# Reordering the gate tiles, the convolution transposes and the first block transpose at the end of the odd layer

**Profiler page.** The page is one execution under the profiler, slowest core; times in us unless marked ns, Lnnn a source line. Parts: engine busy times, 40 slices in busy tenths (PEclk is TensorE's granted clock), DMA queues, the critical chain, the costliest instruction groups (busy, mean ns, idle before and its releaser), DMA issues.

```text
span 1048.7 us, 12550 instructions
## 1 busy us (share of the span) xinstructions
PE 999.3 (95%) x5104; PEld 798.7 (76%) x5104; DVE 576.1 (55%) x764; ACT 400.6 (38%) x644; POOL 63.7 (6%) x53
## 2 busy tenths in 40 slices
PE   2989998999999999999999999989899999999997
PEld 2767776888888888888888878867668886677786
DVE  4436765746642244344334473456654856889963
ACT  3425654076532233134214254333463721222551
POOL 2300212000000000000000000013000100000300
PEclk9989999999999999999999999999999999999999
DMA  6551110234223422233222323222031355755121
GB/s 211 76 139 53 41 41 3 81 120 161 81 81 109 145 109 81 81 106 134 81 81 81 106 95 120 92 81 81 1 139 51 121 167 149 185 136 159 61 81 81
DMA packets 63359, 104.82 MB, mean 100 GB/s; under 512 B 3973, under 2 KB 27398, under 8 KB 63174
## 3 DMA queue, kind: packets, MB, share of 16 engines
q1 hardware_dynamic: 61184, 101.50, 29.5%
q10 hardware_dynamic: 2118, 2.52, 1.8%
HBM read 99.43 MB, written 4.58 MB: 99 GB/s over the span
## 4 chain that ended last, share of the span: by engine, by line
PE 76%; DVE 7%; ACT 2%; issue 2%; DVEq 0%
PE acc L744 22%; PE acc L745 22%; PE acc L746 22%; PE ps L1031 2%; PE psT L903 1%; PE psT L882 1%; DVE wlr L1817 1%; PE psT L1016 1%; DVE psT L2178 1%; PE acc L1005 1%; ACT wh L1417 1%; PE ps L903 1%; DVE rt L1844 0%; ACT lg L1499 0%; DVE ysum L2168 0%
## 5 line engine op out<-in xcount | busy, mean ns | idle before, releaser
L1817 DVE TENSOR_TENSOR wlr<-wl,wh 128x2048 fp32r<-128x2048 f32 (+1 forms) x66 | 145.2, 2204 | 77.6 <-ACT wh L1417 77.6
L744 PE MATMUL acc<-act_hi,wh 128*128 128x512 f32 x464 | 184.9, 398 | 0.3 <-DVE wlr L1817 0.3
L746 PE MATMUL acc<-act_hi,wlr 128*128 128x512 f32 x464 | 181.8, 392 | 0.0
L745 PE MATMUL acc<-act_lo,wh 128*128 128x512 f32 x464 | 181.8, 392 | 0.0
L1417 ACT ACTIVATE wh<-wl 128x2048 fp32r<-128x2048 f32 (+1 forms) x68 | 124.1, 1831 | 58.9 <-DMA wl<-in_w_up_dram 36.4
L744 PE MATMUL acc<-wh,act_hi 128*128 128x512 f32 (+1 forms) x352 | 133.6, 380 | 0.0
L746 PE MATMUL acc<-wh,act_lo 128*128 128x512 f32 (+1 forms) x352 | 130.6, 371 | 0.0
L745 PE MATMUL acc<-wlr,act_hi 128*128 128x512 f32 (+1 forms) x352 | 130.4, 370 | 0.0
L744 PEld LDWEIGHTS acc<-act_hi,wh 128*128 128x128 f32 x464 | 87.8, 189 | 23.2 <-issue 4.2
L746 PEld LDWEIGHTS acc<-act_hi,wlr 128*128 128x128 f32 x464 | 87.7, 189 | 18.7
L745 PEld LDWEIGHTS acc<-act_lo,wh 128*128 128x128 f32 x464 | 87.9, 189 | 17.3
(11 more groups left out here) (232 smaller groups left out, 1346.6 us busy)
## 6 DMA issues: line engine op xcount, KB each, us to landing
wl<-in_w_up_dram SPq DMA_DIRECT2D x16, 1024.0 KB, 6.3
wl<-in_w_down_dram SPq DMA_DIRECT2D x16, 1024.0 KB, 6.4
wl<-in_c_w_in_dram SPq DMA_DIRECT2D x20, 512.0 KB, 4.9
raw<-in_w_in_dram SPq DMA_DIRECT2D x18, 512.0 KB, 5.1
shifted<-glu_dram SPq DMA_DIRECT2D x32, 262.0 KB, 4.7
wl<-in_a_w_in_dram SPq DMA_DIRECT2D x8, 1024.0 KB, 6.2
wl<-in_w_out_dram SPq DMA_DIRECT2D x4, 1024.0 KB, 6.9
wl<-in_ab_w_out_dram SPq DMA_DIRECT2D x4, 1024.0 KB, 8.0
```

Source lines behind the costliest of these rows:

```text
L744: pe.matmul(dst, hi, x_hi, start=first, stop=False)
L745: pe.matmul(dst, hi, x_lo, start=False, stop=False)
L746: return pe.matmul(dst, lo, x_hi, start=False, stop=last)
L1817: dve.tensor_tensor(wlr[slot][:, kk, cols], wl[slot][:, kk, cols], wh[slot][:, kk, cols].bitcast(F32), ALU.subtract).then_inc(wlo_done, 1)
```

**Timings so far.**

| | before |
|---|---|
| median of 3 runs | 1050.63 us (1050.49 to 1051.0) |
| profiled execution, its own time | 1050.49 us |
| its span in the profile | 1048.7 us |
| TensorE (PE) busy | 999.3 us, 95% |
| VectorE (DVE) busy | 576.1 us, 55% |
| ScalarE (ACT) busy | 400.6 us, 38% |
| GpSimd (POOL) busy | 63.7 us, 6% |

**Task.**

```python
def odd_mixer(h, w_in, dw_w, dw_b, ln_g, ln_b, w_out):
    proj = h @ w_in
    a, b, gate = jnp.split(proj, [CONV_WIDTH, 2 * CONV_WIDTH], axis=-1)     # 3 x 1024 columns
    glu = a * jax.nn.sigmoid(b)
    conv = lax.conv_general_dilated(                                       # depthwise, 31 taps, causal
        glu, dw_w.astype(glu.dtype), window_strides=(1,), padding=[(CONV_K - 1, 0)],
        dimension_numbers=('NWC', 'WIO', 'NWC'), feature_group_count=CONV_WIDTH)
    cf = conv.astype(jnp.float32) + dw_b.astype(jnp.float32)
    mu = jnp.mean(cf, axis=-1, keepdims=True)
    var = jnp.mean(jnp.square(cf - mu), axis=-1, keepdims=True)
    cn = (cf - mu) * lax.rsqrt(var + EPS) * ln_g.astype(jnp.float32) + ln_b.astype(jnp.float32)
    y = jax.nn.silu(cn).astype(h.dtype) * jax.nn.silu(gate)
    return y @ w_out
```

**Patch.** On TensorE the two loops over N_GY and N_GZ become one. The transpose of convolution tile 4 stays behind token block 1 of N_GY; that of tile 5 moves from the middle of block 0 of N_GZ to the end of block 3 of N_GY; those of tiles 6 and 7 stay behind blocks 0 and 1 of N_GZ. The transpose of the first normalised block moves from the middle of block 3 of N_GZ to the start of the N_CO0 loop. On ScalarE the load of the exp/ln tables moves ahead of the last `conv_out`, and the gate output of block 3 of N_GZ moves ahead of the hi part of the first transposed block.

```diff
-            for b in range(NBLK):
-                token_tile(N_GY, b, 0)
+            for n in (N_GY, N_GZ):
+                for b in range(NBLK):
+                    token_tile(n, b, 0)
+                    if b == 0:
+                        conv_taps(KT - 2 if n == N_GY else KT - 1)
+                    token_tile(n, b, 1)
+                    if (n, b) in ((N_GY, 1), (N_GY, 3), (N_GZ, 0), (N_GZ, 1)):
+                        turn_conv({(N_GY, 1): 4, (N_GY, 3): 5, (N_GZ, 0): 6, (N_GZ, 1): 7}[n, b])
+            for b in range(NBLK):
                 if b == 0:
-                    conv_taps(KT - 2)
-                token_tile(N_GY, b, 1)
-                if b == 1:
-                    turn_conv(KT - 4)
-            for b in range(NBLK):
-                token_tile(N_GZ, b, 0)
-                if b == 0:
-                    conv_taps(KT - 1)
-                    turn_conv(KT - 3)
-                if b == NBLK - 1:
                     turn_block(3, 0)
-                token_tile(N_GZ, b, 1)
-                if b < 2:
-                    turn_conv(KT - 2 + b)
-            for b in range(NBLK):
                 block_turned(3, b)
                 token_tile(N_CO0, b, 0)
                 if b < NBLK - 1:
@@ -1730,20 +1723,18 @@
             conv_out(6)
             hi(N_CO0, 1)
             gate_out(N_GZ, 1)
+            exp_ln_tables()
             conv_out(KT - 1)
-            exp_ln_tables()
             act.wait_ge(mv_done, NBLK)
             chain.link(act.activation(rst, bnm[:, :, 1], ACT.Ln, bias=eps[:, 0:1], scale=1.0))
             act.activation(rst, rst, ACT.Exp, scale=-0.5).then_inc(rstd_done, 1)
             for b in range(NBLK):
                 act.wait_ge(cn_done, b + 1)
                 act.activation(un[:, b % 2, :], un[:, b % 2, :], ACT.Silu).then_inc(csilu_done, 1)
-                if b == 0:
-                    gate_out(N_GZ, 2)
+                if b < 2:
+                    gate_out(N_GZ, b + 2)
                 if b >= 1:
                     hi_turned(3, b - 1)
-                if b == 1:
-                    gate_out(N_GZ, 3)
             hi(N_CO1, 0)
```

**Forecast.** TensorE was taken to set the time at the odd layer's end; waits of 3.0 - 1.4 + 1.8 = +3.4 us took 1050.6 to 1054.0 us, range 1052.5 to 1055.2 us.

**After the run.** Slower: a run takes 0.76% more time than it did.

| | before | after |
|---|---|---|
| median beside each other, 4 runs each | 1050.56 us (1049.88 to 1051.0) | 1058.33 us (1058.22 to 1058.69) |
| ratio, 95% interval | | 1.0076 (1.0057 to 1.0093) |
| median in a later session, 21 and 10 runs | 1053.44 us (1049.54 to 1055.39) | 1058.41 us (1054.55 to 1060.02) |
| ratio, 95% interval | | 1.0056 (1.0037 to 1.0074) |
| span of the profiled execution | 1048.7 us | 1054.3 us |

What follows compares the result with a forecast made beforehand.

Steps and rivals of the forecast that it cites:

- The cause of the waits: Convolution tile 5's transpose, right behind the last N_GY tile: TensorE stands still for VectorE's sum, about 3.0 us added.
- The wait that goes: Transpose of tile 7: TensorE arrives 3.0 us later, VectorE's sums slip under 1 us, so the 1.38 us wait goes: -1.4 us.
- The wait for the split of the first block: First normalised block's transpose after all N_GZ: TensorE stands through hand-over, ScalarE's copy and part of VectorE's subtraction, about 1.8 us.
- The table load: Ahead of the last convolution copy: adds 1.28 us to a side chain still ahead of TensorE, so costs nothing.
- Sum of the waits: Odd layer's end: 3.0 - 1.4 + 1.8 = +3.4 us, slower by 0.32%.
- a wait was priced at its length only: Odd layer's end: the forecast added new waits and subtracted removed ones by length, 3.0, -1.4 and 1.8 us.
- the time before was taken as one number: Whole kernel: the forecast started from 1050.6 us and added 3.4 us to reach 1054.0 us.

Runs made afterwards that it cites:

- run 51: Not a label but a count: the kernel before, unchanged, was run 51 times more and took from 1049.54 to 1055.39 us.

**Why the prediction was wrong.**

It forecast slower, by 3.4 us, to 1054.0 us (1052.5 to 1055.2 us). The kernel was slower, at 1058.33 us, 7.8 us above before and outside the range. **The sum was made of waits alone and had no term for TensorE's clock.** The waits made 3.3 us, as forecast; the other 4.5 us go with a lower granted clock of TensorE, a mean of 0.980 to 0.981 in the four runs of the changed kernel and 0.986 in the profiled execution before.

**The cause of the waits was forecast.** The transpose of convolution tile 5 was put ahead of all N_GZ matmuls, where VectorE's sum for it is not ready. In the trace of the changed kernel TensorE waits 2.96 us for it (forecast: 3.0 us); before, N_GZ matmuls and the taps of tile 7 ran in that time. With this one transpose put back, the last stage of the kernel (from the eviction of the last N_GY tile to the last matmul) was 1.66 us longer than before; as changed it was 3.32 us longer, or 4.94 us in the execution where the clock fell. The timed runs point the same way, more weakly and on two chips: 1.0026 times before (1.0012 to 1.0039) with the transpose back, 1.0056 (1.0037 to 1.0074) as changed.

**The wait that goes** (1.38 us, for the sum of tile 7) went, as forecast; it came back when the transpose of tile 5 was put back. The forecast had VectorE's sum for tile 7 slip by under 1 us. Counted from the start of the last stage it slipped by 1.05 us at full clock and by 2.65 us where the clock fell, and TensorE still came after it.

**The wait for the split of the first block** was forecast at 1.8 us and measured 1.62 us. With only the transpose of tile 5 back in its place, it is nearly all of the 1.66 us that are left. The sum took the terms as independent, and they are not: with the block transpose back in its old place, and tile 5 early and the table load ahead of the last copy as in the changed kernel, the stage was only 0.2 us shorter, as the gated block itself then came late (waits of 0.29 and 0.90 us).

**The table load** was said to cost nothing. In the changed kernel this holds: the gated block ended at 996.91 us and TensorE reached its transpose at 999.25 us. With the block transpose put back, the 1.28 us load stood in the chain to the gated block, ahead of the copy of tile 7, and the block came too late for TensorE. So the load was free because the block transpose had also been moved back; what it costs otherwise was not measured by itself.

**Sum of the waits.** 3.4 us was forecast. Where the clock did not fall in it, the last stage was 3.32 us longer in the trace (78.97 against 75.65 us). This part of the sum was right.

**The first step that failed: a wait was priced at its length only.** In the first trace of the changed kernel, some 1.5 us after the 2.96 us standstill, the granted clock fell from 1.00 to 0.5, for about 3.4 us, and equal matmuls began every 0.42 us in place of every 0.24 us. That made the stage 80.59 us in place of 78.97 us: 1.6 us more. The fall does not come each time: it was in one of two profiled executions of the changed kernel, and was not in one of a kernel that kept the same wait. With 13 useless matmuls in the standstill, so that TensorE was never idle but the transpose came no sooner, the clock stayed at 1.00 and the stage was 78.97 to 79.01 us, in three of three profiled executions. One fall in three against none in three does not by itself show that the standstill is the cause. The timed runs add to it. On one chip, the mean granted clock was 0.9798 for the changed kernel, 0.9843 with the standstill filled and 0.9835 before; four of the ten runs of the changed kernel (1059.6 to 1060.0 us) had 0.977, lower than in any other run, the lowest of which was 0.980, and none of the 12 filled runs was below 0.981. The times of the four fit late earlier stretches and the fall together: 1050.5 + 4.4 + 4.9 = 1059.8 us. Their clock does not fit as well: one fall, 3.3 us at about half clock in 1058 us, lowers the mean by only 0.0015, and 0.981 less that is 0.979. No trace shows those four runs, so what the rest is stays open.

The Trainium skill, page "TensorE: Matmul & The Clock Gate", Part 1, has two clock states of 1.2 and 2.4 GHz, set by how busy the array has been, and says that the number of matmuls at the slow clock is "run-variable", by where a kernel starts against the hardware's own count. The rows agree on the two levels (0.5 and 1.00) and on the variation from execution to execution.

**The second step that failed: the time before was taken as one number.** Its three runs lay within 0.5 us (1050.49 to 1051.0), and the forecast, with a range of 2.7 us, had no term for more. The kernel before, run 51 times more, took from 1049.54 to 1055.39 us, with a granted clock from 0.988 down to 0.981. The clock in stretches far ahead of the change, from 150 to 200 us (0.97 and 0.93) and from 700 to 800 us (0.95 and 0.91), differs between executions of the same instructions, and the last stage starts up to 4.7 us later. In the changed kernel's second profiled execution this gave 4.45 us of its 7.7 us, and the waits 3.3 us, with no fall at the change. The four runs of before beside the first result were all from the short end (1049.88 to 1051.0 us), the four of the changed kernel were 1058.22 to 1058.69 us. In a later session, with 21 and 10 runs, the difference of the medians was 4.97 us.

So 7.8 us of the first measurement are: 3.3 us of waits, shown; and 4.5 us of clock, either 1.6 us behind the first wait and 2.9 us in the earlier stretches, or all in the earlier stretches. Which of the two it was in those four runs stays open, since timed runs leave only their mean clock, and that (0.980 to 0.981) fits both. Whether the changed kernel falls into the late pattern oftener than before stays open too. Five sets of runs of kernels with the same earlier instructions (the transpose of tile 5 put back, the block transpose put back, and three with filled waits), less the length that each added to the last stage in its trace, had means of 1051.5 to 1052.6 us, beside means of before of 1051.6 and 1052.8 us: no sign of it. The changed kernel itself, with a mean of 1058.45 us in the later session, leaves 1055.1 us if the clock never fell behind the wait and 1053.5 us if it always did, 0.8 to 2.4 us above the mean of before beside it.

**What to carry to other kernels.**

An instruction that waits for another engine belongs behind independent work that covers the wait: compare when the operand is ready with when the in-order engine arrives. Here moving one transpose ahead of half a tile and one set of taps cost 1.66 us at full clock, and 3.28 us in the execution where the clock fell behind it. A standstill of TensorE of about 3 us can cost its length and half as much again in clock, as it did in one of three traces, so price both, and fill the gap to tell them apart. Undo the moves one by one and in pairs: two costs that share a chain do not add up. Before forecasting to 0.3%, look at how far the kernel before spreads, and compare traces from an event ahead of the change, not from the start: 30 timed runs spread over 4.7 us, but the last stage, where the clock did not fall, repeated to within 0.04 us in the four traces of the changed kernel and of its filled forms.

**What was not expected of the hardware.**

The granted clock behind one and the same 2.96 us standstill differed: down to 0.5 from about 972 to 975 us in one execution, 1.00 throughout in two others. Waits of 1.38 and 1.62 us were followed by no fall in any of the profiled executions. In a program of one core, with the same instructions on TensorE ahead of it, the start of the last stage moved from 966.67 to 971.36 us between executions, and the granted clock of the earlier stretches with it (from 700 to 800 us 0.95 in the first of the two, 0.91 in the second).
